# A hybrid decoder layer on eight cores: the order of the splits, sums and up products at the entry of the feed-forward part

## The chip, the cores and the metric

The kernel runs on all eight cores of one Trainium2 chip. Each core computes 256 of the 2048 positions of the sequence and exchanges nothing with the others; keys and values of all earlier positions are computed on each core itself. The metric is the device time of the slowest core in microseconds.

## The reference

One layer: a combined input projection feeds a short gated convolution and a causal attention with forget gates; both are normalised, concatenated and projected by w_o. Then comes the gated feed-forward part. All is float32.

```python
x = x + mix @ w_o[l]                       # mix: 1024 wide, normalised per half
h = rmsnorm(x, g_ffn[l])
u = causal_dwconv(h @ w_up[l], w_ffn_conv[l])   # 3 taps over positions
a, g = u[..., :D_FF], u[..., D_FF:]        # D_FF = 2816
x = x + (jax.nn.silu(g) * a) @ w_down[l]
return rmsnorm(x, g_final)
```

The width of the model is 1024, so in tiles of 128 there are C = 8 tiles of x and h, and F = 22 tiles of the feed-forward width.

## The kernel before

A float32 product is made of three products of rounded parts: each operand is split into a high part (ScalarE copies it to the rounded type) and a low part (the difference, by VectorE or GpSimd), and `split_product` issues hi·hi, hi·lo and lo·hi (L84 to L86). Activations stand as columns, weights as rows of slabs of 128 x 1024.

The slabs come in one fixed order (keys, values, own projections, 8 output slabs, 44 up slabs). The class `Slabs` holds them: a ring of RAW = 3 buffers takes the loads (`load`, L175, issued by SyncE, waits until the slab three earlier is split), a ring of PLACES = 4 takes the parts. `high` (L194, ScalarE) waits for the load and for the products of the slab four earlier; `low` (L201, GpSimd) waits for `high` and counts `slabs.split`, on which TensorE waits.

The change is in `mix_and_feed`, the last of three stages; the stage before it is the attention. All order is written out by hand, per engine, with semaphores; each engine works its queue strictly in order. SPLIT is the first slab that is split in this stage, the fourth output slab; FIRST_UP is the first up slab.

TensorE first projects the mixed heads: two groups (convolution half, attention half) of four pairs of output tiles, 24 matmuls a pair. `sum_y` (L1469, L1471) sums the squares of the attention output over the partitions by a product with ones; its second part waits for ScalarE's square of the last y. From it come rms_mix (L1578, a square root), the reciprocal (L1643), mix (L1646), mix_hi (L1583) and mix_lo (L1650), which the second group needs.

x1 is the sum of the projection and the residual (L1656, VectorE, from PSUM). From each of its tiles ScalarE makes h_hi (L1589) and the square (L1593), VectorE makes h_lo (L1661) and adds the square to x1_sq (L1669). The norm's factor isn't applied to h: the up products run on x1 times the gain, and the factor rstd_h is multiplied onto their result, z (L1679). So TensorE may begin up products with the first tile of h, but z needs the sum of all squares: `sum_x1` (L1501), the root rms_h (L1597) and the reciprocal rstd_h (L1671).

The loop over f = 0..21 follows. TensorE: two up slabs of 24 matmuls (`up`), and 24 matmuls of `down` with a lag of two passes. VectorE: z for both halves, the taps (L1687), ff (L1693, behind ScalarE's Silu L1610), ff_lo (L1696) and dn_lo (L1699). ScalarE: the first tap of both halves (L1605), then the high parts of the next two up slabs, Silu, ff_hi, dn_hi. GpSimd: only the low parts of the slabs.

Of the kernel before, what the change touches and what calls it, by code (L numbers as in the profile page):

```python
# [1323 lines left out]
def mix_and_feed(nc, k, a, out, psum, slabs):  # L1324

    with ExitStack() as ctx:
# [119 lines left out]
        @block.gpsimd  # L1446
        def _(pool):
            g = nc.gpsimd

            for n in range(SPLIT, FIRST_UP + PLACES):  # L1450
                slabs.low(pool, KV_SLABS + n)
            for f in range(F):
                for half in range(2):
                    slabs.low(pool, KV_SLABS + FIRST_UP + PLACES + 2 * f + half)
            for c in range(0, C, 2):

                pool.wait_ge(x2_squared, c + 2)
                g.tensor_tensor(sq[:, c, 0:OWN], sq[:, c, 0:OWN], sq[:, c + 1, 0:OWN], ALU.add).then_inc(x2_added, 1)
            pool.wait_ge(rstd_o_ready, 1)
            pool.wait_ge(x2_scaled, OUT_ON_POOL)  # L1460
            for c in range(OUT_ON_POOL):
                g.tensor_tensor(out_sb[:, c, :], x1[:, c, 0:OWN], rstd_o[:, :], ALU.mult).then_inc(out_ready[0], 1)

        @block.tensor
        def _(pe):
# [7 lines left out]
            def project_pair(group, pair):  # L1473

                n = FIRST_O + O_PAIRS * group + pair
                pe.wait_ge(slabs.split, KV_SLABS + n + 1)
                hi, lo = (w.rearrange("p c n -> p (c n)").rearrange("p (i n) -> p i n", i=KT) for w in slabs.place(n))
                for c in (2 * pair, 2 * pair + 1):
                    cols = slice(c % 2 * P, (c % 2 + 1) * P)
                    for i in range(KT):  # L1480
                        if c == 0 and group == 1:
                            pe.wait_ge(mix_split, i + 1)
                        elif c == SUM_BANK and group == 0 and i == 0:
                            pe.wait_ge(sums_placed, 2)
                        elif c == C - 1 and group == 0 and i == 0:
                            pe.wait_ge(rms_ready, 1)
                        end = split_product(nc, psum[:, c, 0:Q],
                                            [(hi[:, i, cols], lo[:, i, cols], mix_hi[:, KT * group + i, :],
                                              mix_lo[:, KT * group + i, :])], group == 0 and i == 0,
                                            group == 1 and i == KT - 1)  # L1490
                end.then_inc(mixed, 1)

            for group in range(2):
                for pair in range(O_PAIRS):
                    project_pair(group, pair)
                    if group == 0 and pair == 0:
                        sum_y()

# [3 lines left out]

            def up(f):
                for half in range(2):
                    n = 2 * f + half
                    bank = n % UP_BANKS
                    hi, lo = slabs.place(FIRST_UP + n)
# [5 lines left out]
                    for c in range(C):  # L1513
                        if n == 0:
                            pe.wait_ge(h_split, c + 1)
                        if n == 1 and c == 0:
                            sum_x1()
                        end = split_product(nc, psum[:, bank, 0:Q],
                                            [(hi[:, c, :], lo[:, c, :], h_hi[:, c, :], h_lo[:, c, :])], c == 0,
                                            c == C - 1)  # L1520
                    end.then_inc(raised, 1)
# [21 lines left out]
            for f in range(F + DOWN_LAG):  # L1543
                if f < F:
                    up(f)
# [17 lines left out]
        def _(act):  # L1563
# [10 lines left out]
            slabs.high(act, KV_SLABS + SPLIT)  # L1574
            act.wait_ge(y_ready, 1)
# [11 lines left out]
            for c in range(C):  # L1587
                act.wait_ge(x1_ready, c + 1)
                nc.scalar.activation(h_hi[:, c, :], x1[:, c, :], ACT.Copy,  # L1589
                                     scale=g_ffn[:, c:c + 1]).then_inc(h_hi_ready, 1)  # L1590
                if c == 0:
                    act.wait_ge(y_summed, 1)
                nc.scalar.activation(sq[:, c, :], x1[:, c, :], ACT.Square).then_inc(x1_squared, 1)  # L1593
                if c % 2 == 1:
                    slabs.high(act, KV_SLABS + FIRST_UP + c // 2)
# [37 lines left out]
        def _(dve):  # L1633
# [19 lines left out]
            for c in range(C + 1):  # L1653
                if c < C:
                    dve.wait_ge(mixed, O_PAIRS + c // 2 + 1)
                    v.tensor_tensor(x1[:, c, :], psum[:, c, 0:Q], x_own[:, c, :], ALU.add).then_inc(x1_ready, 1)  # L1656
                c -= 1
                if c < 0:
                    continue
                dve.wait_ge(h_hi_ready, c + 1)  # L1660
                v.scalar_tensor_tensor(h_lo[:, c, :], x1[:, c, :], g_ffn[:, c:c + 1], h_hi[:, c, :].bitcast(F32),  # L1661
                                       ALU.mult, ALU.subtract).then_inc(h_split, 1)

                if c >= 1:
                    dve.wait_ge(x1_squared, c + 1)
                    if c >= 2:
                        dve.wait_ge(x1_added, c - 1)
                    before = sq[:, 0, :] if c == 1 else x1_sq[:, :]
                    v.tensor_tensor(x1_sq[:, :], before, sq[:, c, :], ALU.add).then_inc(x1_added, 1)  # L1669
# [142 lines left out]
```

## Time and profile before

| | us |
|---|---|
| three runs, median (lowest to highest) | 638.6 (635.61 to 646.69) |
| profiled execution, its slowest core (span) | 640.3 |
| spans of the eight cores in it | 625.1 to 640.3 |
| TensorE busy in the span | 584.6 (91%) |
| VectorE | 424.2 (66%) |
| ScalarE | 306.3 (48%) |
| GpSimd | 280.5 (44%) |

The profile is that of core 4. The page's chain of the work that ended last has VectorE with 16% of the span (ff 5%, dn_lo 4%, ff_lo 3%) and ScalarE with 10% (the high parts of slabs 5%), while TensorE has 3%. A matmul's busy time includes its pipeline, so that neighbours overlap; start to start is what a matmul costs. In the rows, a name stands for a tile: `w_lo<-w_raw,w_hi` is the low part of a slab, `x<-psum,x_own` is x1, `x_sq` is x1_sq, `wk_hi` in this stage holds the parts of mix.

### The profile page before, as it was taken

What the parts mean: (1) busy time and instruction counts of PE and PEld (TensorE: products, weight loads), DVE (VectorE), ACT (ScalarE), POOL (GpSimd) and SP (SyncE); (2) the same over time, 40 slices, a digit from 0 to 9 for tenths busy, and PEclk for the clock granted to TensorE, in tenths of its full rate; (3) what the DMA queues carried; (4) which work ended last, traced back from release to release, by engine and by line L of the source; (5) the groups of instructions that cost most, each with busy time, mean ns of one, the idle gap of its engine ahead of it and who ended that gap; (6) DMA issues with size and microseconds to landing.
All of it is one profiled execution on the core that took longest, in us unless ns stands there. A gap on an engine that the chain in (4) does not pass through costs nothing. (4 is left out here: it accounts for less than half of the span.)

```text
span 640.3 us, 10969 instructions; the slowest of 8 cores (625.1 to 640.3 us)
## 1 busy us (share of the span) xinstructions
PE 584.6 (91%) x4244; PEld 550.1 (86%) x4244; DVE 424.2 (66%) x589; ACT 306.3 (48%) x500; POOL 280.5 (44%) x170
## 2 busy tenths in 40 slices
PE   7998799999899975899979998969999999999974
PEld 5798589899898975888978997959999999999974
DVE  2553655654824343687788976686887888877874
ACT  4634226026133333138957686545445454455543
POOL 3831020020007577417645563653566555665522
PEclk8998999999999987889989999989999999999997
DMA  7688276476347988997878970562455454565412
GB/s 221 179 186 143 94 194 134 131 137 136 93 172 109 169 206 207 216 248 173 193 173 188 238 189 13 203 214 79 163 192 183 179 189 151 189 191 172 164 34 67
DMA packets 48908, 104.23 MB, mean 163 GB/s; under 512 B 5404, under 2 KB 25532, under 8 KB 47164
## 3 DMA queue, kind: packets, MB, share of 16 engines
q1 hardware_dynamic: 48712, 103.52, 62.8%
q8 instruction: 34, 0.56, 0.4%
q14 instruction: 18, 0.15, 0.1%
q10 hardware_dynamic: 144, 0.00, 0.0%
HBM read 84.32 MB, written 19.19 MB: 162 GB/s over the span
## 5 line engine op out<-in xcount | busy, mean ns | idle before, releaser
L201 POOL TENSOR_TENSOR w_lo<-w_raw,w_hi 128x1024 fp32r<-128x1024 f32 (+1 forms) x72 | 179.9, 2513 | 158.1 <-ACT w_hi L194 158.1
L84 PE MATMUL psum<-h_hi,w_hi 128*128 128x258 f32 x352 | 103.2, 293 | 6.4 <-DVE h_lo L1661 5.8
L85 PE MATMUL psum<-h_lo,w_hi 128*128 128x258 f32 x352 | 100.1, 285 | 0.0
L86 PE MATMUL psum<-h_hi,w_lo 128*128 128x258 f32 x352 | 99.8, 284 | 0.0
L194 ACT ACTIVATE w_hi<-w_raw 128x1024 fp32r<-128x1024 f32 (+1 forms) x72 | 73.5, 1050 | 31.2 <-DMA w_raw<-in_w_own 12.7
L84 PEld LDWEIGHTS psum<-h_hi,w_hi 128*128 128x128 f32 x352 | 66.9, 190 | 11.1 <-DVE h_lo L1661 6.9
L84 PE MATMUL psum<-w_hi,x_hi 128*128 128x260 f32 x256 | 74.0, 289 | 2.4 <-DVE logits L704 2.4
L1021 POOL TENSOR_TENSOR p_lo<-p_sb,p_hi 128x516 fp32r<-128x516 f32 x37 | 49.2, 1337 | 54.8 <-ACT p_hi L1162 54.4
L86 PE MATMUL psum<-w_hi,x_lo 128*128 128x260 f32 x256 | 73.0, 285 | 0.0
L85 PE MATMUL psum<-w_lo,x_hi 128*128 128x260 f32 x256 | 72.8, 284 | 0.0
L472 POOL TENSOR_TENSOR k_lo<-k_f,k_hi 128x512 fp32r<-128x512 f32 (+1 forms) x20 | 23.7, 1186 | 104.7 <-ACT k_hi L587 104.7
L85 PEld LDWEIGHTS psum<-h_lo,w_hi 128*128 128x128 f32 x352 | 67.4, 191 | 0.1
L86 PEld LDWEIGHTS psum<-h_hi,w_lo 128*128 128x128 f32 x352 | 67.3, 191 | 0.0
L84 PE MATMUL psum<-x_hi,wk_hi 128*128 128x512 f32 x128 | 52.7, 412 | 3.1 <-DVE x_lo L658 3.0
L1156 ACT ACTIVATE p_sb<-psum 128x516 f32<-128x516 f32 x64 | 38.2, 597 | 33.3 <-PE psum L1074 29.6
L1532 PE MATMUL psum<-ff_hi,dn_hi 128*128 128x256 f32 x176 | 49.5, 281 | 4.5 <-DVE dn_lo L1699 4.5
L84 PEld LDWEIGHTS psum<-w_hi,x_hi 128*128 128x128 f32 x256 | 49.0, 191 | 3.2 <-DVE logits L704 2.9
L86 PE MATMUL psum<-x_hi,wk_lo 128*128 128x512 f32 x128 | 50.9, 398 | 0.0
L85 PE MATMUL psum<-x_lo,wk_hi 128*128 128x512 f32 x128 | 50.8, 397 | 0.0
L1242 DVE TENSOR_TENSOR run_max<-run_max,psum 128x516 f32<-128x516 f32 x56 | 38.6, 689 | 18.5 <-PE psum L1054 12.6
L85 PEld LDWEIGHTS psum<-w_lo,x_hi 128*128 128x128 f32 x256 | 48.9, 191 | 0.6 <-issue 0.5
L1534 PE MATMUL psum<-ff_lo,dn_hi 128*128 128x256 f32 x176 | 49.3, 280 | 0.0
(193 smaller groups left out, 1617.0 us busy)
## 6 DMA issues: line engine op xcount, KB each, us to landing
w_raw<-in_w_up SPq DMA_DIRECT2D x44, 512.0 KB, 4.4
dn_raw<-in_w_down SPq DMA_DIRECT2D x22, 512.0 KB, 3.7
v_d<-v_st SPq DMA_DIRECT2D x16, 512.0 KB, 4.6
w_raw<-in_w_own SPq DMA_DIRECT2D x16, 512.0 KB, 7.6
v_h<-v_d SPq DMA_DIRECT2D x8, 1024.0 KB, 8.4
x_raw<-in_x_chunks SPq DMA_DIRECT2D x15, 512.0 KB, 7.8
k_hi_d<-k_hi SPq DMA_DIRECT2D x16, 256.0 KB, 4.6
k_lo_d<-k_lo SPq DMA_DIRECT2D x16, 256.0 KB, 6.4
```

The lines of the kernel that those rows point to most:

```text
L84: nc.tensor.matmul(out, l_hi, r_hi, start=start and n == 0, stop=False)
L85: nc.tensor.matmul(out, l_hi, r_lo, start=False, stop=False)
L86: last = nc.tensor.matmul(out, l_lo, r_hi, start=False, stop=stop and n == len(parts) - 1)
L194: self.nc.scalar.activation(hi, raw, ACT.Copy).then_inc(self.hi_ready, 1)
L201: self.nc.gpsimd.tensor_tensor(lo, raw, hi.bitcast(F32), ALU.subtract).then_inc(self.split, 1)
L472: g.tensor_tensor(k_lo[:, n % 2, cols], k_f[:, n % 2, cols], k_hi[:, n % 2, cols].bitcast(F32), ALU.subtract).then_inc(k_split, 1)
L1021: g.tensor_tensor(p_lo[:, n % SPLIT_RING, :, :], p_sb[:, n % P_RING, :, :], p_hi[:, n % SPLIT_RING, :, :].bitcast(F32), ALU.subtract).then ...
L1156: nc.scalar.activation(p_sb[:, n % P_RING, :, :], score_ps(n), ACT.Exp).then_inc(exp_done, 1)
L1242: v.tensor_tensor(run_max[:, :, :], run_max[:, :, :], first_ps, ALU.max).then_inc(maxed, 1)
L1532: nc.tensor.matmul(to, dn_hi[:, f % 2, cols], ff_hi[:, f % 2, :], start=f == 0 and c % 2 == 0, stop=False, skip_group_check=True)
L1534: nc.tensor.matmul(to, dn_hi[:, f % 2, cols], ff_lo[:, f % 2, :], start=False, stop=False, skip_group_check=True)
```

## The change

GpSimd waits until the last y is made before it splits the slabs of this stage, and until h_split reaches 2, 4, 8 and 8 before it splits the first four up slabs. ScalarE computes a square root of a constant column ahead of the square of y (which loads the table), and in the entry it makes both h_hi of a pair, then a slab's high part, then both squares; the fourth slab's high part stands behind the last squares. VectorE makes both x1 of a pair, both h_lo, and then adds the squares of the pair before; the last two additions stand at the end. TensorE does the sum of y 12 matmuls later, and of the first two up slabs first tiles 0 to 5 of each, then 6 and 7 of each, and then the sum of x1.

```diff
--- before.py
+++ after.py
@@ -1447,8 +1447,12 @@
         def _(pool):
             g = nc.gpsimd
 
-            for n in range(SPLIT, FIRST_UP + PLACES):
+            pool.wait_ge(y_ready, 1)
+            for n in range(SPLIT, FIRST_UP):
                 slabs.low(pool, KV_SLABS + n)
+            for n in range(PLACES):
+                pool.wait_ge(h_split, (2, 4, C, C)[n])
+                slabs.low(pool, KV_SLABS + FIRST_UP + n)
             for f in range(F):
                 for half in range(2):
                     slabs.low(pool, KV_SLABS + FIRST_UP + PLACES + 2 * f + half)
@@ -1470,55 +1474,67 @@
                 pe.wait_ge(y_squared, 1)
                 nc.tensor.matmul(sum_ps, ones[:, :], sq[:, LAST_PAIR, :], start=False, stop=True).then_inc(y_summed, 1)
-            def project_pair(group, pair):
-
+            def project_tile(group, pair, c):
                 n = FIRST_O + O_PAIRS * group + pair
-                pe.wait_ge(slabs.split, KV_SLABS + n + 1)
                 hi, lo = (w.rearrange("p c n -> p (c n)").rearrange("p (i n) -> p i n", i=KT) for w in slabs.place(n))
-                for c in (2 * pair, 2 * pair + 1):
...
-                end.then_inc(mixed, 1)
+                cols = slice(c % 2 * P, (c % 2 + 1) * P)
...
+                return end
 
             for group in range(2):
                 for pair in range(O_PAIRS):
-                    project_pair(group, pair)
-                    if group == 0 and pair == 0:
+                    pe.wait_ge(slabs.split, KV_SLABS + FIRST_O + O_PAIRS * group + pair + 1)
+                    project_tile(group, pair, 2 * pair)
+                    if group == 0 and pair == 1:
                         sum_y()
+                    project_tile(group, pair, 2 * pair + 1).then_inc(mixed, 1)
 
             def sum_x1():
                 pe.wait_ge(x1_added, C - 1)
                 nc.tensor.matmul(h_sum_ps, ones[:, :], x1_sq[:, :], start=True, stop=True).then_inc(x1_summed, 1)
 
+            def up_tiles(n, cs):
+                bank = n % UP_BANKS
+                hi, lo = slabs.place(FIRST_UP + n)
+                for c in cs:
+                    if n < 2:
+                        pe.wait_ge(h_split, c + 1)
+                    end = split_product(nc, psum[:, bank, 0:Q],
+                                        [(hi[:, c, :], lo[:, c, :], h_hi[:, c, :], h_lo[:, c, :])], c == 0,
+                                        c == C - 1)
+                return end
+
+            def up_first():
+
+                for part in (range(C - 2), range(C - 2, C)):
+                    for n in range(2):
+                        if part[0] == 0:
+                            pe.wait_ge(slabs.split, KV_SLABS + FIRST_UP + n + 1)
+                            pe.wait_ge(x1_ready, n + 1)
+                        end = up_tiles(n, part)
+                        if part[0] > 0:
+                            end.then_inc(raised, 1)
+                sum_x1()
+
             def up(f):
                 for half in range(2):
                     n = 2 * f + half
-                    bank = n % UP_BANKS
-                    hi, lo = slabs.place(FIRST_UP + n)
                     pe.wait_ge(slabs.split, KV_SLABS + FIRST_UP + n + 1)
                     if n >= UP_BANKS:
                         pe.wait_ge(z_ready, n - UP_BANKS + 1)
                     else:
                         pe.wait_ge(x1_ready, n + 1)
-                    for c in range(C):
-                        if n == 0:
-                            pe.wait_ge(h_split, c + 1)
-                        if n == 1 and c == 0:
-                            sum_x1()
-                        end = split_product(nc, psum[:, bank, 0:Q],
-                                            [(hi[:, c, :], lo[:, c, :], h_hi[:, c, :], h_lo[:, c, :])], c == 0,
-                                            c == C - 1)
-                    end.then_inc(raised, 1)
+                    up_tiles(n, range(C)).then_inc(raised, 1)
 
             def down(f):
                 pe.wait_ge(dn_split, f + 1)
@@ -1541,7 +1557,9 @@
                     end.then_inc(lowered, 1)
 
             for f in range(F + DOWN_LAG):
-                if f < F:
+                if f == 0:
+                    up_first()
+                elif f < F:
                     up(f)
                 if f >= DOWN_LAG:
                     down(f - DOWN_LAG)
@@ -1572,6 +1590,7 @@
                 nc.scalar.activation(k[to][HD:P, LAST_PAIR % 2, :], psum[HD * half:HD * (half + 1), SUM_BANK, 0:Q],
                                      ACT.Copy).then_inc(sums_placed, 1)
             slabs.high(act, KV_SLABS + SPLIT)
+            nc.scalar.activation(rms_o[:, 0:1], k["eps"][:, :], ACT.Sqrt)
             act.wait_ge(y_ready, 1)
             nc.scalar.activation(sq[:, LAST_PAIR, :], k["y"][:, KT + LAST_PAIR, :], ACT.Square).then_inc(y_squared, 1)
             act.wait_ge(y_summed, 1)
@@ -1584,15 +1603,17 @@
             for n in range(SPLIT + 2, FIRST_UP):
                 slabs.high(act, KV_SLABS + n)
             act.wait_ge(vectors_loaded, 4 * DMA)
-            for c in range(C):
-                act.wait_ge(x1_ready, c + 1)
-                nc.scalar.activation(h_hi[:, c, :], x1[:, c, :], ACT.Copy,
-                                     scale=g_ffn[:, c:c + 1]).then_inc(h_hi_ready, 1)
-                if c == 0:
-                    act.wait_ge(y_summed, 1)
-                nc.scalar.activation(sq[:, c, :], x1[:, c, :], ACT.Square).then_inc(x1_squared, 1)
-                if c % 2 == 1:
-                    slabs.high(act, KV_SLABS + FIRST_UP + c // 2)
+            act.wait_ge(y_summed, 1)
+            for pair in range(C // 2):
+                for c in (2 * pair, 2 * pair + 1):
+                    act.wait_ge(x1_ready, c + 1)
+                    nc.scalar.activation(h_hi[:, c, :], x1[:, c, :], ACT.Copy,
+                                         scale=g_ffn[:, c:c + 1]).then_inc(h_hi_ready, 1)
+                if pair < C // 2 - 1:
+                    slabs.high(act, KV_SLABS + FIRST_UP + pair)
+                for c in (2 * pair, 2 * pair + 1):
+                    nc.scalar.activation(sq[:, c, :], x1[:, c, :], ACT.Square).then_inc(x1_squared, 1)
+            slabs.high(act, KV_SLABS + FIRST_UP + PLACES - 1)
             act.wait_ge(x1_summed, 1)
             nc.scalar.activation(rms_h[:, :], h_sum_ps, ACT.Sqrt, bias=k["eps"][:, :],
                                  scale=1.0 / D).then_inc(rms_h_ready, 1)
@@ -1650,23 +1671,27 @@
                 v.tensor_tensor(mix_lo[:, KT + c, :], mix[:, c, :], mix_hi[:, KT + c, :].bitcast(F32),
                                 ALU.subtract).then_inc(mix_split, 1)
             dve.wait_ge(x_loaded, DMA)
-            for c in range(C + 1):
-                if c < C:
-                    dve.wait_ge(mixed, O_PAIRS + c // 2 + 1)
+
+            def add_square(c):
+                dve.wait_ge(x1_squared, c + 1)
+                if c >= 2:
+                    dve.wait_ge(x1_added, c - 1)
+                before = sq[:, 0, :] if c == 1 else x1_sq[:, :]
+                v.tensor_tensor(x1_sq[:, :], before, sq[:, c, :], ALU.add).then_inc(x1_added, 1)
+
+            for pair in range(C // 2):
+                dve.wait_ge(mixed, O_PAIRS + pair + 1)
+                for c in (2 * pair, 2 * pair + 1):
                     v.tensor_tensor(x1[:, c, :], psum[:, c, 0:Q], x_own[:, c, :], ALU.add).then_inc(x1_ready, 1)
-                c -= 1
-                if c < 0:
-                    continue
-                dve.wait_ge(h_hi_ready, c + 1)
-                v.scalar_tensor_tensor(h_lo[:, c, :], x1[:, c, :], g_ffn[:, c:c + 1], h_hi[:, c, :].bitcast(F32),
-                                       ALU.mult, ALU.subtract).then_inc(h_split, 1)
-
-                if c >= 1:
-                    dve.wait_ge(x1_squared, c + 1)
-                    if c >= 2:
-                        dve.wait_ge(x1_added, c - 1)
-                    before = sq[:, 0, :] if c == 1 else x1_sq[:, :]
-                    v.tensor_tensor(x1_sq[:, :], before, sq[:, c, :], ALU.add).then_inc(x1_added, 1)
+                for c in (2 * pair, 2 * pair + 1):
+                    dve.wait_ge(h_hi_ready, c + 1)
+                    v.scalar_tensor_tensor(h_lo[:, c, :], x1[:, c, :], g_ffn[:, c:c + 1], h_hi[:, c, :].bitcast(F32),
+                                           ALU.mult, ALU.subtract).then_inc(h_split, 1)
+                for c in (2 * pair - 2, 2 * pair - 1):
+                    if c >= 1:
+                        add_square(c)
+            for c in (C - 2, C - 1):
+                add_square(c)
             dve.wait_ge(rms_h_ready, 1)
             v.reciprocal(rstd_h[:, :], rms_h[:, :]).then_inc(rstd_h_ready, 1)
             dve.wait_ge(rstd_h_ready, 1)
```

## Rows read from the trace of the kernel before

**Rows 1.** The cores: span from first to last instruction, mean granted TensorE clock.

```profile
core 4: 640.3 us, clock 0.963
```

**Rows 2.** Busy us (instructions) by engine in a stretch; granted clock, DMA share, GB/s.

```profile
425.00:430.00 5.00, 1.42 (x5) 1.13 (x6) 4.87 (x4) 1.29 (x3) 3.84 (x2) 0.60 0.42 137
```

**Rows 3.** Timeline of VectorE, entry: start us, us, engine, line, work, count, idle before.

```profile
396.43 1.99 DVE L1639 TENSOR_TENSOR y<-num,rden 128x258 f32<-128x258 f32 x1
...
411.27 0.76 DVE L1656 TENSOR_TENSOR x<-psum,x_own 128x258 f32<-128x258 f32 x2 [4.37 <-PE psum L86]
...
424.37 2.28 DVE L1661 SCALAR_TENSOR_TENSOR h_lo<-x,g_ffn,h_hi 128x258 fp32r<-128x258 f32 x1
426.56 2.57 DVE L1669 TENSOR_TENSOR x_sq<-x_sq,sq 128x258 f32<-128x258 f32 x1
429.06 0.47 DVE L1661 SCALAR_TENSOR_TENSOR h_lo<-x,g_ffn,h_hi 128x258 fp32r<-128x258 f32 x1
429.46 0.41 DVE L1669 TENSOR_TENSOR x_sq<-x_sq,sq 128x258 f32<-128x258 f32 x1
432.01 1.77 DVE L1671 RECIPROCAL rstd_h<-rms_h 128x258 f32<-128x258 f32 x1 [2.14 <-ACT rms_h L1597]
...
435.02 0.43 DVE L1679 TENSOR_TENSOR z_sb<-psum,rstd_h 128x258 f32<-128x258 f32 x1 [0.79 <-PE psum L86]
```

**Rows 4.** Timeline of GpSimd, entry.

```profile
395.76 2.38 POOL L201 TENSOR_TENSOR w_lo<-w_raw,w_hi 128x1024 fp32r<-128x1024 f32 x1 [4.79 <-ACT w_hi L194]
...
407.04 7.16 POOL L201 TENSOR_TENSOR w_lo<-w_raw,w_hi 128x1024 fp32r<-128x1024 f32 x3 [2.96 <-ACT w_hi L194]
...
424.01 4.85 POOL L201 TENSOR_TENSOR w_lo<-w_raw,w_hi 128x1024 fp32r<-128x1024 f32 x2 [3.57 <-ACT w_hi L194]
```

**Rows 5.** Timeline of GpSimd, one pass of the loop.

```profile
456.06 5.09 POOL L201 TENSOR_TENSOR w_lo<-w_raw,w_hi 128x1024 fp32r<-128x1024 f32 x2 [3.73 <-ACT w_hi L194]
```

**Rows 6.** Timeline of VectorE, the same pass and the start of the next.

```profile
453.67 0.75 DVE L1679 TENSOR_TENSOR z_sb<-psum,rstd_h 128x258 f32<-128x258 f32 x2
...
462.49 0.75 DVE L1679 TENSOR_TENSOR z_sb<-psum,rstd_h 128x258 f32<-128x258 f32 x2
```

**Rows 7.** Timeline of ScalarE, entry.

```profile
398.89 1.28 ACT L1578 ACT_TABLE_LOAD   x1
...
414.31 1.06 ACT L194 ACTIVATE w_hi<-w_raw 128x1024 fp32r<-128x1024 f32 x1 [0.98 <-DMA w_raw<-in_w_up]
...
423.83 0.50 ACT L1589 ACTIVATE h_hi<-x,g_ffn 128x258 fp32r<-128x258 f32 x1
...
425.25 1.04 ACT L194 ACTIVATE w_hi<-w_raw 128x1024 fp32r<-128x1024 f32 x1
```

**Rows 8.** Timeline of TensorE, entry.

```profile
396.79 0.60 PE L1469 MATMUL psum<-y_sq,ones 128*128 128x258 f32 x2
...
399.28 0.47 PE L84 MATMUL psum<-wk_hi,w_hi 128*128 128x258 f32 x1
...
408.11 0.28 PE L84 MATMUL psum<-wk_hi,w_hi 128*128 128x258 f32 x1
...
419.68 0.28 PE L84 MATMUL psum<-h_hi,w_hi 128*128 128x258 f32 x1
...
430.40 1.06 PE L1501 MATMUL psum<-x_sq,ones 128*128 128x258 f32 x2
```

**Rows 9.** Timeline of SyncE's DMA queue, the first up slab.

```profile
409.47 0.33 SPq L175 DMA_DIRECT2D w_raw<-in_w_up  x1
```

**Rows 10.** Timeline of GpSimd, an earlier stage.

```profile
233.37 2.68 POOL L201 TENSOR_TENSOR w_lo<-w_raw,w_hi 128x1024 fp32r<-128x1024 f32 x1 [1.11 <-ACT w_hi L194]
```

**Rows 11.** Timeline of VectorE at the same time.

```profile
233.37 0.43 DVE L236 TENSOR_TENSOR prod<-c_gate,x_in 128x260 f32<-128x260 f32 x1
233.84 2.36 DVE L243 TENSOR_SCALAR conv_mixed<-prod,w_conv 128x258 f32<-128x258 f32 x1
```

**Rows 12.** All slab loads of the run (L175).

```profile
DMA to landing us min/median/max: 3.3/4.7/12.6
```

More of the change, by code:

```diff
@@ L1471, in sum_y @@
                 nc.tensor.matmul(sum_ps, ones[:, :], sq[:, LAST_PAIR, :], start=False, stop=True).then_inc(y_summed, 1)
-            def project_pair(group, pair):
+            def project_tile(group, pair, c):
                 n = FIRST_O + O_PAIRS * group + pair
-                pe.wait_ge(slabs.split, KV_SLABS + n + 1)
                 hi, lo = (w.rearrange("p c n -> p (c n)").rearrange("p (i n) -> p i n", i=KT) for w in slabs.place(n))
-                for c in (2 * pair, 2 * pair + 1):
[L1479 to L1490, printed above, removed]
-                end.then_inc(mixed, 1)
@@ new lines, in project_tile @@
+                cols = slice(c % 2 * P, (c % 2 + 1) * P)
+                for i in range(KT):
+                    if c == 0 and group == 1:
+                        pe.wait_ge(mix_split, i + 1)
+                    elif c == SUM_BANK and group == 0 and i == 0:
+                        pe.wait_ge(sums_placed, 2)
+                    elif c == C - 1 and group == 0 and i == 0:
+                        pe.wait_ge(rms_ready, 1)
+                    end = split_product(nc, psum[:, c, 0:Q],
+                                        [(hi[:, i, cols], lo[:, i, cols], mix_hi[:, KT * group + i, :],
+                                          mix_lo[:, KT * group + i, :])], group == 0 and i == 0,
+                                        group == 1 and i == KT - 1)
```

## The prediction

> **What bounds the kernel now.** I read the table of cores first, since the time is the slowest core's: core 4 spans 640.3 us, at a granted clock of 0.963, so it is not a throttled core [rows 1]. Then the busy times by stretch. TensorE, at nine or ten tenths in most slices of the page, is busy only 1.42 of the 5 us from 425, and VectorE 4.87 [rows 2]. So in the entry to the feed-forward part VectorE is the bound. The timelines say with what: h_lo takes 0.47 us at one place and 2.28 at another, and x_sq 0.41 or 2.57 [rows 3]. The long ones end 0.2 to 0.3 us after a weight split on GpSimd. Its pair at 424.01 lasts 4.85 us, so its halves end near 426.4 and 428.9 [rows 4], and the long h_lo and x_sq end at 426.65 and 429.13. It doesn't concern every instruction: x1 (L1656), with one of its inputs in PSUM, takes 0.38 each although a split runs from 407.04 to 414.20 [rows 3, 4]. A VectorE instruction with both inputs in SBUF therefore waits for the whole GpSimd split (2.39 us).
>
> Last the feed-forward loop. GpSimd's two splits of a pass take 5.09 us [rows 5], and z starts at 453.67 and again at 462.49: 8.82 us a pass [rows 6]. The loop closes through z, the taps and the first high part, 2.39 from z at 453.67 to the splits at 456.06, the splits, 5.09, and then ff_lo and dn_lo, 1.34 from the splits' end at 461.15 to the next z; that is 8.82. TensorE needs 0.1205 a matmul (96 of them from 408.11 to 419.68 [rows 8]), for the 72 of a pass 8.68: just below. So the loop runs by this cross-engine chain, and the end moves with the z products of the first pass, of which the second (z 1) starts at 435.02 [rows 3]. The sum below is therefore made for that instruction.
>
> **The change part by part.** Times are in core 4's clock. In the plan, UP0, UP1... are the up slabs, O5... the output slabs.
>
> *Hold behind y_ready, table, sum later.* The last y (L1639) took 1.99 us under a split that ran from 395.76 to 398.14 [rows 3, 4]. Held back, that split leaves y about 0.41 (a two-input instruction of the same size, x_sq [rows 3]), to 396.84. The sqrt table load, 1.28 us at 398.89 [rows 7], moves to 395.7, while ScalarE idles. The square is then ready at 397.6. TensorE did 24 matmuls, sat with the sum from 396.79 and resumed at 399.28 [rows 8]. Now it does 12 more (1.45 us, to 398.24), finds the square ready, and pays only the two products, 0.70: it resumes at 398.94 with 12 more done. Gain on TensorE 2.49 - 0.70 = 1.8 us. For rms_mix the gain is 1.1 (it starts at 399.1, and not behind the table load at 400.2). The held split ends at 399.3, and the next (behind rms, 400.6 to 403.0) again covers the first mix, which came 1.1 later before; the four mix, four mix_hi and four mix_lo all come 1.1 earlier. Group 1 of TensorE starts at 406.3 instead of 408.11 [rows 8], mix_lo 0 is done at 404.8 and O5's split by 408.3 against a need at 409.2: neither holds it. The Trainium skill (ScalarE: Activation LUTs, What ACT_TABLE_LOAD costs) puts a switch of tables at about 2.66 us with its drain; the trace shows the next instruction 1.30 us behind the load's start. By the page the square would be ready at about 399.0 and TensorE's gain would be 1.4 instead of 1.8.
>
> *h.* x1 of tiles 0 and 1 comes 1.8 earlier, at 409.5 (before 411.27 [rows 3]). The splits O6 and O7 run 408.3 to 413.1 and h_lo 1 waits for the second, to 413.5. UP0's load goes out 1.1 earlier, at 408.4 (before 409.47 [rows 9]); it landed 4.84 later [rows 7], so at 413.2, and its high part stands in ScalarE's queue before the squares: 414.3. Behind it squares 0 and 1, h_hi 2 and 3: 415.7. ScalarE's turn for a pair is four small instructions and one high part of 1.04; the last one ran from 423.83 to 426.29, 2.46 us [rows 7]. Split UP0 is released by h 0 and 1 and starts at 414.3, to 416.7: h_lo 2 waits for it. So the hold doesn't keep the port free of it, since h_lo 2 is later than h_lo 1. h_lo 3 is done at 417.4. Split UP1, 417.8 to 420.2, holds h_lo 4 the same way; h_lo 5 is done at 420.9, two sums of squares follow to 421.7, x1 6 and 7 to 422.4, h_hi 6 and 7 to 423.0, h_lo 7 at 423.5. Before, it ended at 429.53 [rows 3]. This is 6.0 us earlier: three h_lo are still long (1, 2 and 4), but the two long x_sq, 4.4 us over their 0.41, no longer stand ahead of it, and all of it starts 1.1 to 1.8 sooner.
>
> *Two slabs interleaved.* TensorE starts up at 417.8 (before 419.68 [rows 8]), waits for h 4 from 419.2 to 420.6, does tiles 4 and 5, then six tiles of the second slab, and the last two tiles of both by 425.1. Before, the 24 matmuls of the second slab stood behind the sum, until 434.9, and z 1 behind them. They are off the path now.
>
> *Squares last.* Four sums of squares (4 to 7) now stand behind h_lo 7, each waiting for the one before. At 423.5 h_split reaches 8 and releases splits UP2 and UP3 together. The nearest row for a chain of dependent VectorE instructions against a split that comes due is at 233.37. There the split was issued with the first of the chain, took 2.68 instead of 2.39, and the next, dependent one took 2.36 [rows 10, 11]. By this the first sum goes through (423.9) and then GpSimd has the port until 426.25; the second goes through at the seam (426.55), UP3, whose high part is ready at 424.6, takes the port to 428.7, and the third and fourth follow: 429.45. Bounds: nothing taken, 425.2; two splits between, 429.45. I take the second, since the two rows at 233 are nearest in kind. The Trainium skill (SBUF — State Buffer, Who interferes with whom) says that whoever issues first has the pair for its whole instruction. That speaks against this part: the hold ends per instruction, not per chain, while a reading by which a started chain runs through would give 425.2.
>
> *To z 1.* The sum of x1 then starts at 429.5. Before, from its start at 430.40 [rows 8] to the reciprocal at 432.01 [rows 3] took 1.61, at a clock of 0.60 on the mean of that stretch [rows 2]. TensorE is idle from 425.1, so I keep 1.61 (full clock saves at most 0.4): reciprocal 431.1, z 0 at 432.9, z 1 at 433.25, which no longer waits for TensorE. **Gain 435.02 - 433.25 = 1.8 us.** TensorE's slabs 2 and 3 run 430.0 to 436.9, slab 4 waits for its split (437.7), down 0 starts at about 443.5. Before, the four slabs 2 to 5 behind 435.0 took it to at least 435.0 + 96 x 0.1205 = 446.6 by the same count, so TensorE is not late for it. From z 1 on, the queues are the same as before, and the loop's 8.82 hands the gain to the end. Behind GpSimd's new waits stand only further splits; for these wait TensorE (above) and SyncE's loads three slabs on. The nearest call is UP5's load behind split UP2: 426.25 + 4.84 = 431.1, and ScalarE wants it at 435. The extra square root, [128,1], costs ScalarE some 0.2 in idle time; without that cover 0.2 on y's square, which has 0.6 to spare.
>
> Profiled execution: 640.3 - 1.8 = 638.5. It stood 1.7 above the median of the runs, so the median: 638.6 - 1.8 = **636.8 us**.
>
> **Rivals.**
> One split only between the sums: UP3's high part comes later than 426.25 (1.7 of slack), or VectorE gets two turns at the seam. The sum of squares is complete at 427.4, z 1 at 431.2, gain 3.8: 634.8. For it: ScalarE's high part waits for a load; against: UP3's load goes out at 416.7 behind split UP0, and with 4.84 to land it is there 2 us before its turn.
> The chain runs through: complete at 425.2, z 1 at 429.0, gain 6.0: 632.6. Against it stand the row at 233.84 [rows 11] and every long x_sq.
> Slower: late loads in ScalarE's queue. The high parts of UP0 to UP2 stand ahead of h_hi 2, 4 and 6, and each us by which their loads land later than 4.8 moves h_lo 7, and all behind it, by one. From 4.8 + 1.8 = 6.6 us on the gain is gone; at 8.5 us it is 1.9 slower: 640.5. For it: slab loads took up to 12.6 us somewhere in the run; against: their median is 4.7 [rows 12].
> The change doesn't reach the end: TensorE, at 8.68 of 8.82, takes over as the bound of the loop. It starts the loop some 3 us earlier by the sum, so this would need a clock below full: 638.6.
>
> **How the numbers follow.** Chances: forecast 0.52, one split 0.16, chain through 0.12, late loads 0.12, no effect at the end 0.08. About 2% is what a measurement of this kernel can tell from no change; that is 12.8 us, and the three runs shown spread over 11. All five cases lie within it, so same 0.95, faster 0.03 (a better entry together with a luckier attention stage), slower 0.02. The range goes from the chain that runs through less 1.1 to late loads plus 1: 631.5 to 641.5.
>
> **What would show it.** Right: y 0.4 us; no table load at the sum; TensorE in group 1 about 1.8 us sooner after y; three long h_lo; after h_lo 7 one short x_sq, then two long ones under the splits; TensorE idle for over 4 us before L1501's matmul; z 1 directly behind z 0; a pass of 8.82. Wrong: four short x_sq after h_lo 7, a split that starts behind them, or a pass of another length, which would carry any error of mine 20 times.

## The result

The changed kernel against the kernel before: ratio 0.9937, 95% interval 0.9908 to 0.9966. A second measurement on one chip gave 0.9973 (0.9937 to 1.0008). So by the times it is somewhere between no faster and 1% faster, well within 2%. The medians of all 20 runs of each kernel, 642.82 and 642.48 us, show no difference, and the first ratio looks better than they do because it leaves out every run more than 1.5% above the fastest of its kernel: one lucky run of the changed kernel, 632.74 us, put that line at 642.2 us and so took away ten runs in which every core had a clock of 0.955 or more. The 636.8 us of the prediction stood on the first three runs' median, 638.6; as a ratio it was 0.9972.

With a difference of this size the traces say more than the times. The attention ends on each core at another time (rden, the reciprocal of the attention's last denominators, opens this stage and starts between 382 and 395 us in the changed kernel's cores), and that spread hides the entry. I therefore take, per core, the time from the start of that reciprocal to the start of z 1, from VectorE's timeline (where the row holds both z products, z 1 is its start plus 0.33), and the time from there to the core's last instruction, and average over the eight cores. Before: 40.4 and 206.9 us. Changed: 39.3 and 206.2. Each kernel has one such profile, in which the eight cores differ by 1 to 3 us, so that a few tenths between two means say little by themselves.

The cores of the profiled execution, and the busy times by stretch around the sum of x1 (columns as in [rows 2]), of the changed kernel (its rows here are all of core 2):

```profile
core 2: 641.1 us, clock 0.963
```

```profile
424.90:429.90 5.00, 1.42 (x12) 1.21 (x11) 4.79 (x3) 0.89 (x1) 4.89 (x2) 0.99 0.26 80
429.90:434.50 4.60, 3.84 (x16) 3.65 (x17) 2.63 (x4) 0.48 (x1) 0.00 (x0) 0.50 0.64 258
```

TensorE is again busy for 1.42 of 5 us, as in [rows 2]. The hole has only moved behind the up products. VectorE's timeline, entry, changed kernel:

```profile
395.49 1.77 DVE L1658 RECIPROCAL rden<-den 128x258 f32<-128x258 f32 x1 [2.32 <-ACT den L1590]
397.29 0.43 DVE L1660 TENSOR_TENSOR y<-num,rden 128x258 f32<-128x258 f32 x1
...
410.28 0.76 DVE L1685 TENSOR_TENSOR x<-psum,x_own 128x258 f32<-128x258 f32 x2 [3.42 <-PE psum L86]
411.37 3.24 DVE L1688 SCALAR_TENSOR_TENSOR h_lo<-x,g_ffn,h_hi 128x258 fp32r<-128x258 f32 x2 [0.33 <-ACT h_hi L1610]
...
416.30 2.47 DVE L1688 SCALAR_TENSOR_TENSOR h_lo<-x,g_ffn,h_hi 128x258 fp32r<-128x258 f32 x2 [1.02 <-ACT h_hi L1610]
...
420.03 2.03 DVE L1688 SCALAR_TENSOR_TENSOR h_lo<-x,g_ffn,h_hi 128x258 fp32r<-128x258 f32 x2 [0.25 <-ACT h_hi L1610]
...
423.85 0.89 DVE L1688 SCALAR_TENSOR_TENSOR h_lo<-x,g_ffn,h_hi 128x258 fp32r<-128x258 f32 x2 [0.25 <-ACT h_hi L1610]
424.66 5.95 DVE L1680 TENSOR_TENSOR x_sq<-x_sq,sq 128x258 f32<-128x258 f32 x4
432.44 1.77 DVE L1696 RECIPROCAL rstd_h<-rms_h 128x258 f32<-128x258 f32 x1 [1.83 <-ACT rms_h L1618]
434.24 0.76 DVE L1704 TENSOR_TENSOR z_sb<-psum,rstd_h 128x258 f32<-128x258 f32 x2
```

These answer to [rows 3]. y takes 0.43 for 1.99. A free pair of h_lo takes 0.89 (the last); the three before hold one or more waits. The four sums behind h_lo 7 take 5.95 us together. GpSimd's timeline says why, and answers to [rows 4]:

```profile
397.80 2.42 POOL L201 TENSOR_TENSOR w_lo<-w_raw,w_hi 128x1024 fp32r<-128x1024 f32 x1 [5.96 <-DVE y L1660]
...
415.69 2.41 POOL L201 TENSOR_TENSOR w_lo<-w_raw,w_hi 128x1024 fp32r<-128x1024 f32 x1 [1.36 <-ACT w_hi L194]
418.85 2.53 POOL L201 TENSOR_TENSOR w_lo<-w_raw,w_hi 128x1024 fp32r<-128x1024 f32 x1 [0.76 <-DVE h_lo L1688]
424.82 4.97 POOL L201 TENSOR_TENSOR w_lo<-w_raw,w_hi 128x1024 fp32r<-128x1024 f32 x2 [3.44 <-DVE h_lo L1688]
```

The two splits released by h_lo 7 run from 424.82 to 429.79, inside the sums' 424.66 to 430.61. One by one, the first sum is short, the second starts at 425.18 and takes 2.41, the third starts at 427.70 and takes 2.38, and the fourth, at 430.18, takes 0.43. ScalarE (the table load has moved off the sum, [rows 7]) and TensorE ([rows 8]):

```profile
396.56 1.28 ACT L1593 ACT_TABLE_LOAD   x1
397.85 0.20 ACT L1593 ACTIVATE rms_o<-eps 128x1 f32<-128x1 f32 x1
397.96 0.40 ACT L1595 ACTIVATE sq<-y 128x258 f32<-128x258 f32 x1
```

```profile
421.72 0.39 PE L84 MATMUL psum<-h_hi,w_hi 128*128 128x258 f32 x1 [1.42 <-DVE h_lo L1688]
...
430.66 1.23 PE L1504 MATMUL psum<-x_sq,ones 128*128 128x258 f32 x2 [4.34 <-DVE x_sq L1680]
431.32 0.78 PE L84 MATMUL psum<-h_hi,w_hi 128*128 128x258 f32 x1
```

TensorE's longest wait is now the 4.34 us for the last sum. In us from the rden reciprocal, means over the eight cores:

| | h_lo 7 ends | last sum ends | z 0 | z 1 | z 1 to end |
|---|---|---|---|---|---|
| before | 34.4 | 34.8 | 38.7 | 40.4 | 206.9 |
| changed | 29.5 | 35.4 | 38.9 | 39.3 | 206.2 |

h is ready 4.9 us sooner, and the last sum 0.6 later. What reaches z 1 is only that it follows z 0 at once, where it stood 1.7 behind.

### The profile page after: what moved, and what is told of

It is laid out like the page before. It is cut to its first block and busy times, and to the rows that moved or that the text cites. A ratio compares the mean times of both kernels' runs of the same rounds, so it can differ in the third digit from the quotient of the medians.

```text
span 641.1 us, 10975 instructions; the slowest of 8 cores (627.5 to 641.1 us)
## 1 busy us (share of the span) xinstructions
PE 585.8 (91%) x4244; PEld 551.0 (86%) x4244; DVE 429.1 (67%) x589; ACT 306.6 (48%) x501; POOL 281.7 (44%) x170
## 5 line engine op out<-in xcount | busy, mean ns | idle before, releaser
L1156 ACT ACTIVATE p_sb<-psum 128x516 f32<-128x516 f32 x64 | 38.2, 597 | 28.9 <-PE psum L1074 25.2
L1552 PE MATMUL psum<-ff_hi,dn_lo 128*128 128x256 f32 x176 | 50.3, 286 | 0.0
```

Of the source, the lines that this page charges most:

```text
L1156: nc.scalar.activation(p_sb[:, n % P_RING, :, :], score_ps(n), ACT.Exp).then_inc(exp_done, 1)
L1552: end = nc.tensor.matmul(to, dn_lo[:, f % 2, cols], ff_hi[:, f % 2, :], start=False, stop=last, skip_group_check=True)
```

## Experiments

Times are means over the eight cores from the rden reciprocal, as in the table; "rest" is its last column, from z 1 to the end. The rows are of the slowest core of each run, unless another is named. First the contested part, in four doses.

**both_held.** The splits of up slabs 2 and 3 wait for the last sum.

```diff
-                pool.wait_ge(h_split, (2, 4, C, C)[n])
+                if n < 2:
+                    pool.wait_ge(h_split, (2, 4)[n])
+                else:
+                    pool.wait_ge(x1_added, C - 1)
```

> The changed kernel, but the splits of up slabs 2 and 3 wait for the last sum of squares instead of h_split 8. Measure: mean over cores of the time from the start of the last rden reciprocal to the start of z 1 (before 40.4 us, changed 39.3), and from z 1 to the end (206.9 and 206.2). Theory A (two splits come between the four sums and cost two times 2.4 us): the four x_sq take about 1.8 us together instead of 5.95, z 1 comes 4.0 to 4.3 us earlier (35.1), and the end with it. Theory B (the weights are then late, and the loop pays it back): z 1 comes 4 us earlier, but z 1 to the end grows by as much and the time stays. Theory C (the sums don't matter, TensorE or loads set z 1): 39.3 again.

Measured: z 1 at 34.85, last sum at 31.4, rest 206.3. Ratio 0.9964 (0.9878 to 1.005), too wide to say anything, so it was run again together with the changed kernel.

> The kernel of both_held once more, for its time. Its z 1 stood 5.6 us ahead of the kernel before (34.85 for 40.42 from rden) with the rest to the end as long as there (206.3 for 206.9). If that is all, the ratio is 0.991; first measurement 0.9964 with an interval of 0.9878 to 1.005. Rival (the earlier z 1 is lost to something that the profile doesn't show): 0.998 or more.

> The changed kernel itself beside it, on the same chip. By the profile (z 1 1.2 us earlier, rest 0.7 shorter) the ratio is 0.997; the first measurement had 0.9937 (0.9908 to 0.9966). Theory A: 0.995 to 0.999, and slower than both_held_again by some 0.6%. Rival (the change brings 4 us somewhere outside the entry): 0.994 again, with z 1 to the end below 205 in the profile.

Measured, both_held_again: ratio 0.9905 (0.987 to 0.9941), z 1 at 34.95, rest 206.3. changed_again: 0.9973 (0.9937 to 1.0008), z 1 at 39.1, rest 205.7. Theory A holds in both: the earlier z 1 reaches the end. The two ratios differ by 0.0068, or 4.4 us; the traces by 4.2 at z 1, and by 3.5 at the end, as the rest is 0.6 longer in both_held_again. Timelines of both_held_again, VectorE, then GpSimd:

```profile
421.62 0.89 DVE L1691 SCALAR_TENSOR_TENSOR h_lo<-x,g_ffn,h_hi 128x258 fp32r<-128x258 f32 x2 [0.25 <-ACT h_hi L1613]
422.42 2.02 DVE L1683 TENSOR_TENSOR x_sq<-x_sq,sq 128x258 f32<-128x258 f32 x4
427.55 0.76 DVE L1707 TENSOR_TENSOR z_sb<-psum,rstd_h 128x258 f32<-128x258 f32 x2
428.56 4.31 DVE L1715 SCALAR_TENSOR_TENSOR u_sb<-z_sb,w_ffn_conv,u_sb 128x256 f32<-128x256 f32 x4 [0.25 <-ACT u_sb L1629]
```

```profile
424.52 4.69 POOL L201 TENSOR_TENSOR w_lo<-w_raw,w_hi 128x1024 fp32r<-128x1024 f32 x2 [5.38 <-DVE x_sq L1683]
```

The four sums take 2.02 us, the splits start behind them. The held splits now meet the taps of the first pass (4.31 us where a loop pass has 1.68). From z 1 to the next pass's z that costs 0.2 us in both_held (10.1 for the changed kernel's 9.85) and 0.4 in both_held_again (10.3, where ScalarE waits 2.0 to 2.3 us for the load of a slab on three cores). It is so little because ff, behind the taps, waits for GpSimd's next pair of splits in either kernel: on core 5 of both_held ff takes 1.73 us, on core 2 of the changed kernel 2.59.

**one_held.** Only slab 3 is held (`n < 3` and `(2, 4, C)[n]` in the diff above).

> The changed kernel, but only the split of up slab 3 waits for the last sum of squares; slab 2 still goes at h_split 8. Theory A: exactly one split comes between, the four x_sq take about 3.9 us, and z 1 comes 2.0 to 2.3 us earlier than in the changed kernel (37.1 from rden). Theories B and C as for both_held: B the same to z 1 but nothing at the end, C 39.3.

Measured: 37.1, as theory A has it. VectorE, then GpSimd:

```profile
414.41 4.01 DVE L1683 TENSOR_TENSOR x_sq<-x_sq,sq 128x258 f32<-128x258 f32 x4
```

```profile
414.57 2.50 POOL L201 TENSOR_TENSOR w_lo<-w_raw,w_hi 128x1024 fp32r<-128x1024 f32 x1 [3.44 <-DVE h_lo L1691]
418.50 2.39 POOL L201 TENSOR_TENSOR w_lo<-w_raw,w_hi 128x1024 fp32r<-128x1024 f32 x1 [1.43 <-DVE x_sq L1683]
```

Two, one and no split between the sums: 5.95, 4.01 and 2.02 us, and z 1 at 39.3, 37.1 and 34.9. z 1 gains 0.2 to 0.3 more per split than the sums do, because the step from the last sum to the reciprocal shortens too (1.8, 1.5 and 1.3 us): TensorE waits 4.3, 2.4 and 0.4 us for the last sum, and the changed kernel's matmuls behind the wait run at the lower clock (0.50 in the second stretch above).

**no_holds.** No waits on h_split.

```diff
-                pool.wait_ge(h_split, (2, 4, C, C)[n])
```

> The changed kernel without the four waits on h_split (the wait on y_ready stays). Theory A: the splits of slabs 0 and 1 were late for their high parts anyway; slab 2 moves forward to stand in the way of h_lo 5 or the sums before it, slab 3 comes between the last sums as before. The same number of splits is waited for, so rden to z 1 stays within 1 us of 39.3. Rival (the holds are what brings the gain): 40.4 or more.

Measured: 38.7, so the four holds bring nothing; z 1 even comes 0.4 to 0.5 us sooner without them. This isn't won at the sums, of which the last ends at 35.3 (35.4 and 35.2 with the holds). It is the step from there to the reciprocal, 1.4 us for 1.8: TensorE waits 2.6 us for the last sum and not 4.3, and on seven of the eight cores the sum of x1 still runs at the higher clock. VectorE, then GpSimd:

```profile
422.68 2.02 DVE L1687 SCALAR_TENSOR_TENSOR h_lo<-x,g_ffn,h_hi 128x258 fp32r<-128x258 f32 x2 [0.25 <-ACT h_hi L1609]
424.63 3.99 DVE L1679 TENSOR_TENSOR x_sq<-x_sq,sq 128x258 f32<-128x258 f32 x4
```

```profile
421.40 2.62 POOL L201 TENSOR_TENSOR w_lo<-w_raw,w_hi 128x1024 fp32r<-128x1024 f32 x1 [2.93 <-ACT w_hi L194]
424.69 2.58 POOL L201 TENSOR_TENSOR w_lo<-w_raw,w_hi 128x1024 fp32r<-128x1024 f32 x1 [0.67 <-ACT w_hi L194]
```

Slab 2 stands in the way of h_lo 6 instead of a sum; slab 3 comes between the sums as before.

**adds_in_pair.** The squares not last.

```diff
@@ ScalarE
-                if pair < C // 2 - 1:
-                    slabs.high(act, KV_SLABS + FIRST_UP + pair)
                 for c in (2 * pair, 2 * pair + 1):
                     nc.scalar.activation(sq[:, c, :], x1[:, c, :], ACT.Square).then_inc(x1_squared, 1)
-            slabs.high(act, KV_SLABS + FIRST_UP + PLACES - 1)
+                slabs.high(act, KV_SLABS + FIRST_UP + pair)
@@ VectorE
-                for c in (2 * pair - 2, 2 * pair - 1):
+                for c in (2 * pair, 2 * pair + 1):
                     if c >= 1:
                         add_square(c)
-            for c in (C - 2, C - 1):
-                add_square(c)
```

> The changed kernel with each pair's squares ahead of the high part on ScalarE and added directly behind its h_lo, so that only two sums stand behind h_lo 7. Theory A: the split of slab 2 comes due with the first of them, the second waits for one split: z 1 1 to 2 us earlier than in the changed kernel (37.3 to 38.3 from rden). Rival (squares last is a gain by itself): z 1 later than 39.3.

Measured: 37.4. Two sums stand behind h_lo 7, one split comes between (2.96 us for the two). Squares last isn't a gain as long as the two splits aren't held back from the sums.

**held_pair.** adds_in_pair with the diff of both_held.

> The kernel of adds_in_pair with the splits of up slabs 2 and 3 held behind the last sum, as in both_held; so it differs from both_held only in that the squares aren't last. Theory A: with the port free the order of the squares is worth little: h_lo 7 ends at 31.0 instead of 29.5, but only two sums stand behind it instead of four; z 1 at 35.2 to 35.6 (both_held 34.85). Rival (squares last costs by itself, as adds_in_pair at 37.4 against 39.3 seems to say): 34.5 or less.

Measured: 37.0, neither what the theory nor what its rival said, and 2.1 worse than both_held although the last sum ends only 0.5 later (31.9 for 31.4). TensorE is late. Its timeline on core 4:

```profile
427.76 0.39 PE L84 MATMUL psum<-h_hi,w_hi 128*128 128x258 f32 x1 [2.82 <-DVE h_lo L1689]
...
428.78 0.42 PE L84 MATMUL psum<-h_hi,w_hi 128*128 128x258 f32 x1
...
431.36 0.42 PE L84 MATMUL psum<-h_hi,w_hi 128*128 128x258 f32 x1
...
433.73 0.60 PE L1507 MATMUL psum<-x_sq,ones 128*128 128x258 f32 x2
```

It waited 2.82 us for h 4 (both_held_again: 1.56), and some matmuls later the granted clock fell to the lower level, 0.215 us a matmul instead of 0.12, up to 431.8. The sum of x1, queued behind these products, starts at 433.73, over 2 us after the last x_sq, which ended at 431.65. The 17 matmuls at the lower clock take 3.6 us for the 2.1 that they take at the higher one, which makes 1.5 us of this. Six of the eight cores show the fall, behind waits of 2.5 to 3.3 us. On the two others the clock stayed up although they waited 2.74 us (core 3) and 3.26 us (core 2), and there the sum starts 0.6 us behind the last x_sq; core 3 has z 1 at 35.35, where theory A has it. So with the splits held back, squares last pays in two ways: about half a us as on core 3, and more where the later h 4 costs TensorE its clock.

**The parts of the change alone**, put onto the kernel before. y_part has the y_ready wait, the table load and the later sum of y; interleave has `up_first`; y_interleave has both.

> The kernel before with the change's first part alone: GpSimd waits for y_ready, the sqrt table is loaded ahead, the sum of y comes 12 matmuls later. Theory A: y takes 0.43, x1 0 comes 1.8 us earlier after rden, and since all behind it shifts, rden to z 1 falls from 40.4 by 1.1 to 1.8 (38.6 to 39.3). Rival (the entry waits for VectorE's port and for loads further on, which swallow it): 40.0 to 40.4.

Measured: 40.4, no gain; by this the theory fell and the rival's range (40.0 to 40.4) holds. x1 0 comes 2.1 earlier (14.8 for 16.9), h_lo 7 only 0.4, because the same splits stand in the way; and z 1 waits for TensorE's second slab, 2.1 us behind z 0.

> The kernel before with the interleaving of the first two up slabs and the sum of x1 behind both, alone. Theory A: z 1 no longer waits for TensorE's second slab; it follows z 0 by 0.33 us where the mean over the cores was 1.7, while z 0 stays: rden to z 1 39.0 to 39.3. Rival (the sum of x1 now stands behind 24 more matmuls and z 0 comes later by as much): 40.4 or more.

Measured: 40.7; my theory fell. z 1 does follow z 0 by 0.33, but z 0 comes 1.6 later: the last sum ends at 35.2 (34.8 before) and the reciprocal starts 3.4 us after it, where it was 2.1. In TensorE's queue the sum of x1 stands behind the last tiles of both slabs. Core 2, then core 7:

```profile
420.93 0.39 PE L84 MATMUL psum<-h_hi,w_hi 128*128 128x258 f32 x1 [1.52 <-DVE h_lo L1676]
422.10 0.60 PE L1501 MATMUL psum<-x_sq,ones 128*128 128x258 f32 x2
```

```profile
423.48 0.58 PE L84 MATMUL psum<-h_hi,w_hi 128*128 128x258 f32 x1 [2.59 <-DVE h_lo L1676]
...
429.83 0.60 PE L1501 MATMUL psum<-x_sq,ones 128*128 128x258 f32 x2
```

On cores 1, 2 and 4, which have the same pattern, the sum starts 0.9 us behind the last x_sq and the reciprocal 2.1 us behind it, as before, and z 1 stands at 39.5, 40.5 and 39.5. On the other five cores TensorE waited 2.3 to 2.6 us for h, the granted clock fell to its lower level, and the reciprocal comes 2.9 to 5.6 us behind the last x_sq. So what interleaving loses alone is mostly the clock of the matmuls that now stand in front of the sum.

> The kernel before with the first part (y_ready, table, later sum of y) and the interleaving, but without the holds on h_split and with the squares where they were. Alone the two gave 40.4 and 40.7 us to z 1, since the one moved z 0 by -0.4 and left TensorE's second slab in front of z 1, and the other took that slab away and put 9 more matmuls in front of the sum. Theory: together the sum waits for these matmuls again, z 0 at 39.0 to 39.9 and z 1 0.33 behind it, 39.3 to 40.2; what holds and squares-last do is then within 1 us of nothing. Rival (they are the useful part): 40.4 or more.

Measured: 39.0 (z 0 at 38.6), as good as or better than the whole change (39.1 and 39.3). So these two parts bring all of the change's gain, and only together; holds and squares last add nothing to them as they are. Seven of the eight cores keep the higher clock here and have the reciprocal 2.1 us behind the last sum; on the eighth, where TensorE waited 2.26 us for h, it is 3.4. Why fewer cores meet the long wait than with interleaving alone isn't shown.

**The loop.**

less_down:

```diff
-                    nc.tensor.matmul(to, dn_hi[:, f % 2, cols], ff_lo[:, f % 2, :], start=False, stop=False,
-                                     skip_group_check=True)
```

> The changed kernel with the down product's part of ff_lo left out: 8 of the 72 matmuls of each pass are gone. Theory A (the pass is bound by the chain over VectorE, ScalarE and GpSimd): a pass stays at 8.82 us and z 1 to the end loses under 1 us of 206.2. Rival (TensorE bounds the pass): 8 x 0.12 = 0.96 us less in each of 22 passes, 20 us less.

Measured: z 1 to the end 205.0, which is 0.7 to 1.2 less than in the changed kernel and not 20, and a pass still 8.82 in the mean. VectorE's timeline, then the busy times by stretch:

```profile
482.41 0.74 DVE L1702 TENSOR_TENSOR z_sb<-psum,rstd_h 128x258 f32<-128x258 f32 x2
491.21 0.74 DVE L1702 TENSOR_TENSOR z_sb<-psum,rstd_h 128x258 f32<-128x258 f32 x2
```

```profile
460.00:500.00 40.00, 35.51 (x288) 34.64 (x288) 32.89 (x39) 19.29 (x30) 23.79 (x10) 1.00 0.51 175
```

TensorE has 4.5 of 40 us to spare and the pass gets no shorter. It doesn't bound the loop.

held_z_early, on top of both_held (`make_z(f)` is the block that makes the two z products):

```diff
+            make_z(0)
             for f in range(F):
-                (z products of pass f)
...
+                if f + 1 < F:
+                    make_z(f + 1)
                 dve.wait_ge(dn_hi_ready, f + 1)
                 v.tensor_tensor(dn_lo[:, f % 2, :], ...
```

> The kernel of both_held, and on VectorE the z products of pass f+1 stand ahead of dn_lo of pass f instead of behind it. Theory A (the loop's 8.82 us pass is the chain z, taps, high part, two splits, ff_lo, dn_lo, z): dn_lo's 1.1 us leaves the chain, TensorE's 72 matmuls at 0.1205 become the bound, a pass takes about 8.7, so z 1 to the end falls by 2.5 to 3 us from 206.3, and rden to z 1 stays at 34.9. In all 6.5 to 7.5 us below the changed kernel, 7.5 to 9 below the kernel before (ratio 0.986 to 0.988). Rival (TensorE or the weights' loads bound the pass already): 206.3, ratio 0.991.

Measured: a pass takes 9.5 us, z 1 to the end 216.0; the median is 653.68 us beside 646.55 for the kernel before, the lowest 644.39 beside 637.29. VectorE's timeline, then GpSimd's:

```profile
464.38 0.75 DVE L1707 TENSOR_TENSOR z_sb<-psum,rstd_h 128x258 f32<-128x258 f32 x2
465.05 1.22 DVE L1732 TENSOR_TENSOR dn_lo<-dn_raw,dn_hi 128x1024 fp32r<-128x1024 f32 x1
466.19 5.97 DVE L1718 SCALAR_TENSOR_TENSOR u_sb<-z_sb,w_ffn_conv,u_sb 128x256 f32<-128x256 f32 x4
...
473.90 0.75 DVE L1707 TENSOR_TENSOR z_sb<-psum,rstd_h 128x258 f32<-128x258 f32 x2
```

```profile
466.79 5.09 POOL L201 TENSOR_TENSOR w_lo<-w_raw,w_hi 128x1024 fp32r<-128x1024 f32 x2 [4.42 <-ACT w_hi L194]
```

dn_lo now stands between z and the taps, so the splits come due at 466.79 with most of the taps still to do: 5.97 us for the four instead of 1.68. It is the contest of the sums again, once per pass. In the kernel before, the last tap is just under way when the splits start; the order that I took for a mere chain was also what kept the taps clear. The rival of this run (206.3) fell too. Six of the eight cores ran at a mean clock of 0.93; but the two others, at 0.98, have 214.9 and 215.6 us as well.

## Why the prediction was right, and where it wasn't

- **The place and mechanism of the cost** (squares last against the two splits): right, and to the tenth in size. Predicted for the four sums: 423.5 to 429.45, 5.95 us; measured 5.95. The doses settle it: 1.9 to 2.0 us per split taken away at the sums, 2.1 to 2.2 at z 1. One short sum, two long ones and a short one is the order that was predicted. The Trainium skill's lock per instruction (SBUF — State Buffer, Who interferes with whom) agrees with it.
- **y, table, sum of y**: right. y 0.43, the square ready at 2.9 us after rden against 3.0, x1 0 at 14.8 us against 14.9. The next instruction on ScalarE starts 1.29 us behind the table load's start, so the 2.66 us of the Trainium skill (ScalarE: Activation LUTs, What ACT_TABLE_LOAD costs) don't show here.
- **The step that failed: h_lo 7, and with it the gain at z 0.** The term for h_lo 7 was mis-sized. Predicted was an end 6.0 us earlier, at 28.9 us after rden; measured 29.5 (29.3 in changed_again), which is 4.9 earlier in the mean over the cores. Three long h_lo were right. But split 0 started at 20.2 instead of 19.7 on the profile's core, and h_lo 2 and all behind it follow. Most of this is the hold's own: with it the split starts 0.43 us after its high part ends, on every core, and without it, in no_holds, 0.1; the sum had put it at nothing. The rest is the load of the first up slab, whose high part starts at 18.7 us on this core and at 18.9 in the mean, and not at 18.6. The sum of x1 adds a little: from the last sum to the reciprocal the prediction had 1.65, measured 1.8. Its 1.61 was taken as at a clock of 0.60, but that row ends at 430.00, before the sum starts; at the sum the clock was 0.50 before as after. Together z 1 was predicted at 38.6 us after rden and came at 39.3 and 39.1.
- **The two terms of the 1.8.** I had z 0 0.9 us earlier (433.81 to 432.9) and a further 0.9 because z 1 no longer waits for TensorE. Against the mean of the cores before, z 0 is 0.1 to 0.2 later, and the second term is 1.4 (1.7 behind z 0 before, 0.33 after). The sum was worked out on one core, the profile's own, whose last sum ended at 35.2 and whose z 1 stood 1.2 behind z 0, where the means are 34.8 and 1.7. The total at z 1 is 1.2 to 1.3, so the first term was too large and the second too small.
- **Which parts bring it.** The prediction had TensorE's interleaving as something that takes the second slab off the path; alone it costs as much in front of the sum as it saves behind it, mostly by the lower clock on five cores. The gain came only together with the earlier start of the projection.
- **The loop hands the gain on**: right. From z 1 to the end it is 205.6 to 206.9 us in the kernels that leave the loop as it was, whose z 1 lies up to 5.6 us apart, and 8 matmuls less a pass left the pass at 8.82.
- **The rivals.** The one with one split between came true as a kernel of its own (one_held). The one in which the chain of sums runs through (gain 6.0) came true only with both splits held (5.5 to 5.6). TensorE as the loop's bound wasn't seen. Late loads were seen on single cores, as the prediction has them: on core 7 of both_held_again ScalarE waits 4.58 us for the first up slab, its high part starts at 20.9 us where the other cores have 18.4 to 18.9, and z 1 comes at 36.8 for their 34.4 to 34.9.
- **The size at the end.** By the traces 1.2 us at z 1 and 0.7 to 1.2 behind it. Whether the second part belongs to the change stays open, as the cores of the kernel before differ by 3 us in it. The first ratio, 4 us, is more than these and more than the medians show; the second, 1.7 us, agrees. That 0.9973 was measured for a predicted 0.9972 is in part luck: its interval is 0.7% wide, and the stretch behind z 1, from which nothing was expected, made up in the profiles for what z 1 fell short. The stated range, 10 us wide, held all the rivals, so the time alone doesn't confirm the mechanism; the traces do.

both_held is the best kernel of the study: 5.5 to 5.6 us at z 1, and some 6 us or 1% in its second measurement (the first, 0.9964, had too wide an interval to confirm it), with the waits of two splits moved.

## What to carry to other kernels

Where an instruction on one engine waits for a whole one on the other, as VectorE's with both inputs in SBUF did here for GpSimd's, look for chains of dependent small instructions that come due together with the long ones: each link can lose a whole long instruction. A hold helps only if it ends behind the chain, and an order that looks like a mere dependency may be what keeps a chain clear. Where the reported time scatters by more than the effect, measure the stage between two of its own instructions, over all cores, and then check once that the rest didn't change.

## What the runs showed of the hardware that I had not expected

At a seam between two GpSimd splits exactly one waiting VectorE instruction of a chain got through. In the changed kernel it is the second sum, between the splits of slabs 2 and 3, and the third waits again; in the kernel before it is h_lo, and the x_sq behind it waits [rows 3, 4]. Four dependent taps under two splits took 5.97 us in held_z_early, as the four sums took 5.95.

A wait of TensorE can cost more than itself, and not always. In held_pair it waited 2.82 us for h 4 on core 4, and the granted clock then fell to the lower of its two levels, 1.2 GHz (0.215 us a matmul, up to 431.8); in the changed kernel, after a wait of 1.42 us, and in both_held_again, after one of 1.56, it stayed at 2.4 GHz. On core 4 of held_pair that moved the sum of x1 by 1.5 us. But cores 2 and 3 of the same run waited 3.26 and 2.74 us and kept the higher level, so a change that leaves TensorE with such a wait can turn out differently on the cores of one run.
